# Latent attention on one core: values of four heads in one 512-column product, kept for all heads

## The diff under test

The value columns of the weights are laid out apart, as two chunks of 2 blocks by 512 columns (four heads each), loaded into slots 3 and 4 ahead of the first head; slot 1 then holds the keys alone, 256 columns instead of 512. TensorE does the value products of four heads with 512 moving columns into the accumulator banks, both groups within the first head, and ScalarE copies them into a new tile `v_all` that stays for all heads. Slots 3 and 4 of ffn0 are loaded behind all loads of the attention stage. On ScalarE the refill of slot 2 moves from ahead of the copy of the turned probabilities to behind it. The heads on TensorE are unrolled instead of looped; counts that other stages derive from the old semaphore are adjusted.

```diff
-        mla=Phase("mla", {0: MLA_QB * 256, 1: MLA_KVB * 256, 2: 1024}, HEADS, lagging=(2,)),
+        values=Phase("values", {3: 1024, 4: 1024}, 1),
+        mla=Phase("mla", {0: MLA_QB * 256, 1: MLA_KVB * P, 2: 1024}, HEADS, lagging=(2,)),
...
+    v_all = sb("v_all", [P, NT, D])
...
-        def rotated_values(j):
+        def rotated(j):
             if not (isinstance(j, int) and j == 0):
-                pe.wait_ge(h["vev"], j)
+                pe.wait_ge(h["roped"], j)
             project_t(pe, W[1][:, 0:TOK], 0, 256, P, (cqh, cql), MLA_QB).then_inc(used[0], 1)
+
+        def values(n):
+            chunk_ready(pe, ph["values"], 3 + n, 0)
             for t in range(NT):
                 for b in range(MLA_KVB):
-                    last = mm3(pe, W[1][:, TOK + t * P:TOK + (t + 1) * P],
-                               (ckh[:, b, t * P:(t + 1) * P], ckl[:, b, t * P:(t + 1) * P]),
-                               wslot(1, b * 256 + P, b * 256 + 256), b == 0, b == MLA_KVB - 1)
-            last.then_inc(used[1], 1)
+                    last = mm3(pe, acc[:, 2 * n + t, :], (ckh[:, b, t * P:(t + 1) * P], ckl[:, b, t * P:(t + 1) * P]),
+                               wslot(3 + n, b * 512, b * 512 + 512), b == 0, b == MLA_KVB - 1)
+            last.then_inc(used[3 + n], 1)
...
             if first:
-                rotated_values(1)
+                rotated(1)
+                values(0)
             pe.wait_ge(h["p"], i + 1)
             (transposes of the probabilities)
             if more and not first:
-                rotated_values(i + 1)
+                rotated(i + 1)
+            if first:
+                values(1)
             pe.wait_ge(h["ptev"], i + 1)
-            pe.wait_ge(h["vev"], i + 1)
+            if first:
+                pe.wait_ge(m["values"], 1)
             for b in range(NT):
-                last = pe.matmul(W[3][:, 0:TOK], v_sb[:, b, :], prob_t[:, b, :], start=(b == 0), stop=(b == NT - 1))
+                last = pe.matmul(W[3][:, 0:TOK], v_all[:, b, i * P:(i + 1) * P], prob_t[:, b, :], ...)
...
     mla_act, head(i):
             if more:
                 take_qk(i + 1)
-            if not first:
-                refill(split, ph["mla"], 2, i - 1)
+            if first:
+                act.wait_ge(used[3], ph["values"].base[3] + 1)
+                act.activation(v_all[:, :, 0:512], acc[:, 0:2, :], ACT.Copy).then_inc(m["values"], 1)
             act.wait_ge(h["pt"], i + 1)
             act.activation(prob_t[:], W[3][:].rearrange("p (b q) -> p b q", b=NT), ACT.Copy).then_inc(h["ptev"], 1)
+            if first:
+                act.wait_ge(used[4], ph["values"].base[4] + 1)
+                act.activation(v_all[:, :, 512:1024], acc[:, 2:4, :], ACT.Copy).then_inc(m["values"], 1)
+            else:
+                refill(split, ph["mla"], 2, i - 1)
...
     ahead of the first head, ScalarE and VectorE:
+        for n in range(2):
+            split(ph["values"], 3 + n, 0)
         refill of slots 0 and 1
...
     mla_dve:
         def rotate_queries(j):
-            dve.wait_ge(used[1], ph["mla"].base[1] + j + 1)
+            dve.wait_ge(used[0], ph["mla"].base[0] + j + 1)
             dve.tensor_tensor(qr_t[:], W[1][:, 0:TOK], cst("mla_rot"), ALU.mult).then_inc(h["roped"], 1)
-        def take_values(j):
-            ...
-            dve.tensor_copy(v_sb[:], W[1][:, TOK:2 * TOK].rearrange("p (t c) -> p t c", t=NT)).then_inc(h["vev"], 1)
...
     load_next:
+                    if p.name == "mla" and k in ph["values"].widths:
+                        continue
```

More of the change, by code:

```diff
@@ L84, in phases @@
             used[k] += p.count_of(k)
-    ph["down_a"].after, ph["down_b"].after, ph["mla"].after = [ph["down_b"]], [ph["mla"]], [ph["ffn0"]]
+    ph["down_a"].after, ph["down_b"].after = [ph["down_b"], ph["values"]], [ph["mla"]]
+    ph["values"].after, ph["mla"].after = [ph["mla"], ph["ffn0"]], [ph["ffn0"]]
     ph["ffn0"].after, ph["diff"].after, ph["diff_last"].after = [ph["diff"]], [ph["diff_last"], ph["ffn1"]], [ph["ffn1"]]
@@ L228, in lay_out @@
     uq = np.concatenate([uq, uq[..., 160:192], uq[..., 128:160]], 3)
-    chunks("mla", {0: uq, 1: heads(f["mla_w_ukv"][0], 256),
-                   2: rows(f["mla_w_o"][0])})
+    ukv = f["mla_w_ukv"][0].reshape(-1, HEADS, 2, P)
+    chunks("mla", {0: uq, 1: heads(ukv[:, :, 0].reshape(-1, D), P), 2: rows(f["mla_w_o"][0])})
+    chunks("values", {3 + n: heads(ukv[:, 4 * n:4 * n + 4, 1].reshape(-1, 512), 512) for n in range(2)})
     for layer in range(2):
@@ L792, in start_dve @@
         dve.tensor_scalar(mean[:, 2:4], mean[:, 0:2], EPS, None, ALU.mult).then_inc(m["mean"], 1)
-    m = sems("m", "keys sq mean root cn turned xh xl clear_krev rope_k qk")
+    m = sems("m", "keys sq mean root cn turned xh xl clear_krev rope_k values")
     pad(32)
@@ L943, in queries_keys @@
                 pe.wait_ge(m["xl"], 5)
-            project_t(pe, W[0][:, TOK:2 * TOK], 1, 256, 0, (ckh, ckl), MLA_KVB).then_inc(m["qk"], 1)
-        def rotated_values(j):
+            project_t(pe, W[0][:, TOK:2 * TOK], 1, P, 0, (ckh, ckl), MLA_KVB).then_inc(used[1], 1)
+        def rotated(j):
             if not (isinstance(j, int) and j == 0):
-                pe.wait_ge(h["vev"], j)
+                pe.wait_ge(h["roped"], j)
             project_t(pe, W[1][:, 0:TOK], 0, 256, P, (cqh, cql), MLA_QB).then_inc(used[0], 1)
+        def values(n):
+            chunk_ready(pe, ph["values"], 3 + n, 0)
             for t in range(NT):
                 for b in range(MLA_KVB):
-                    last = mm3(pe, W[1][:, TOK + t * P:TOK + (t + 1) * P],
-                               (ckh[:, b, t * P:(t + 1) * P], ckl[:, b, t * P:(t + 1) * P]),
-                               wslot(1, b * 256 + P, b * 256 + 256), b == 0, b == MLA_KVB - 1)
-            last.then_inc(used[1], 1)
+                    last = mm3(pe, acc[:, 2 * n + t, :], (ckh[:, b, t * P:(t + 1) * P], ckl[:, b, t * P:(t + 1) * P]),
+                               wslot(3 + n, b * 512, b * 512 + 512), b == 0, b == MLA_KVB - 1)
+            last.then_inc(used[3 + n], 1)
         def head(i):
@@ L973, in head @@
                 pe.wait_ge(h["ol"], i)
-                if isinstance(i, int) and i == 1:
+                if i == 1:
+                    pe.wait_ge(m["values"], 2)
                     rows_out(pe, 2, oh, ol, True, False).then_inc(used[2], 1)
@@ L987, in head @@
             if more and not first:
-                rotated_values(i + 1)
+                rotated(i + 1)
+            if first:
+                values(1)
             pe.wait_ge(h["ptev"], i + 1)
-            pe.wait_ge(h["vev"], i + 1)
+            if first:
+                pe.wait_ge(m["values"], 1)
             for b in range(NT):
-                last = pe.matmul(W[3][:, 0:TOK], v_sb[:, b, :], prob_t[:, b, :], start=(b == 0), stop=(b == NT - 1))
+                last = pe.matmul(W[3][:, 0:TOK], v_all[:, b, i * P:(i + 1) * P], prob_t[:, b, :], start=(b == 0), stop=(b == NT - 1))
             last.then_inc(h["pv"], 1)
         queries_keys(0)
[L996 to L1001, removed]
+        rotated(0)
+        for i in range(HEADS):
+            head(i)
         rows_out_end(pe, ph["mla"], 2, 2, oh, ol, (h["oh"], HEADS), (h["ol"], HEADS))
@@ L1007, in take_qk @@
         def take_qk(j):
-            act.wait_ge(m["qk"], j + 1)
+            act.wait_ge(used[1], ph["mla"].base[1] + j + 1)
             act.activation(q_sb[:], W[0][:, 0:TOK], ACT.Copy)
@@ L1042, in rotate_queries @@
         def rotate_queries(j):
-            dve.wait_ge(used[1], ph["mla"].base[1] + j + 1)
+            dve.wait_ge(used[0], ph["mla"].base[0] + j + 1)
             dve.tensor_tensor(qr_t[:], W[1][:, 0:TOK], cst("mla_rot"), ALU.mult).then_inc(h["roped"], 1)
-        def take_values(j):
-            if not (isinstance(j, int) and j == 0):
-                dve.wait_ge(h["pv"], j)
-            dve.tensor_copy(v_sb[:], W[1][:, TOK:2 * TOK].rearrange("p (t c) -> p t c", t=NT)).then_inc(h["vev"], 1)
         def head(i):
@@ L1072, in head @@
                 rotate_queries(i + 1)
-                take_values(i + 1)
             dve.wait_ge(h["oh"], i + 1)
@@ L1077, in mla_dve @@
         rotate_queries(0)
-        take_values(0)
+        for n in range(2):
+            split(ph["values"], 3 + n, 0)
         for k in range(2):
@@ L1284, in values @@
             if not (isinstance(j, int) and j == 0):
-                pe.wait_ge(h["vev"], j + DIFF_SEEN)
+                pe.wait_ge(h["vev"], j)
             project_t(pe, W[1][:, 0:TOK], 2).then_inc(used[2], 1)
@@ L1324, in result @@
             pe.wait_ge(h["ptev"], i + 1 + DIFF_SEEN)
-            pe.wait_ge(h["vev"], i + 1 + DIFF_SEEN)
+            pe.wait_ge(h["vev"], i + 1)
             for t in range(NT):
@@ L1358, in last_heads @@
             scores(a)
-            pe.wait_ge(h["vev"], a + 1 + DIFF_SEEN)
+            pe.wait_ge(h["vev"], a + 1)
             for k in range(2):
@@ L2517, in att_values @@
         if part == 0 and not is0(j):
```

(6 more changed lines are left out.)

## What the kernel has to compute

```python
ckv = rms_norm(ckv_kr[..., :MLA_KV_LORA], kv_norm_g)            # 256 wide
kv = (ckv @ w_ukv).reshape(b, s, H, MLA_NOPE + MLA_V)           # 128 + 128 of each head
k_nope, v = kv[..., :MLA_NOPE], kv[..., MLA_NOPE:]
sc = (einsum('bqhd,bkhd->bhqk', qn, k_nope) + einsum('bqhr,bkr->bhqk', qr, k_rope)) * scale
p = softmax(sc, -1)
return einsum('bhqk,bkhd->bqhd', p, v)                          # then @ w_o
```

## Baseline

| what | value |
|---|---|
| median of 3 runs | 1061.57 us (1061.19 to 1061.62) |
| the profiled execution, its span | 1058.9 us |
| TensorE busy | 1032.1 us, 97% of the span |
| VectorE, ScalarE, GpSimd busy | 669.7, 556.9, 414.2 us |
| chain that ended last | TensorE 89%, VectorE 4%, GpSimd 2%, ScalarE 2% |
| granted clock of TensorE, tenths of full speed | 9 in each of 40 slices |
| low half of a 1024-column slot, VectorE / GpSimd | 1.2 us / 2.4 us |
| last head, high half of slot 2 starts on ScalarE | 110.92 us |
| high half of ffn0's slot 3 starts, and lasts | 113.96 us, 1.05 us |
| first square of the stage's output starts | 115.85 us |

### Its profile

How to read it: one execution, slowest core, us unless ns; L and a number is a source line. 1 busy time by engine, 2 the same in 40 slices (tenths; PEclk the granted TensorE clock), 3 DMA queues, 4 the chain that set the end, 5 groups by cost and what they waited for, 6 DMA issues and landing times.

```text
span 1058.9 us, 21783 instructions
## 1 busy us (share of the span) xinstructions
PE 1032.1 (97%) x8214; PEld 948.2 (90%) x8214; DVE 669.7 (63%) x1102; ACT 556.9 (53%) x1010; POOL 414.2 (39%) x281
## 2 busy tenths in 40 slices
PE   9899999999999999899999999999999999999997
PEld 7799699999988998699999997899999999999996
DVE  4555767677666666776776756766676555554445
ACT  5455665555555554756555566644443355554443
POOL 1000234433352334334333454865754375533331
PEclk9999999999999999999999999999999999999999
DMA  8333466665543544266656534233213244446551
GB/s 327 122 116 129 134 216 187 197 196 173 172 173 104 162 134 144 98 217 196 198 178 205 171 102 158 102 121 114 87 61 120 81 138 152 150 138 217 190 179 48
DMA packets 45993, 161.75 MB, mean 153 GB/s; under 512 B 5233, under 2 KB 5489, under 8 KB 45809
## 3 DMA queue, kind: packets, MB, share of 16 engines
q1 hardware_dynamic: 44784, 156.79, 45.3%
q0 software_dynamic: 1152, 4.19, 1.2%
HBM read 159.91 MB, written 1.05 MB: 152 GB/s over the span
## 4 chain that ended last, share of the span: by engine, by line
PE 89%; DVE 4%; POOL 2%; ACT 2%; issue 1%; DMA 1%; DVEq 0%; SPq 0%; ACTq 0%
PE work L400 14%; PE work L402 14%; PE work L401 14%; PE work L1777 9%; PE acc L400 6%; PE acc L401 6%; PE acc L402 5%; PE work L2499 4%; PE work L2511 3%; PE acc L2511 2%; POOL low L369 1%; PE acc L2028 1%; PE acc L2042 1%; PE acc L2044 1%; PE work L992 1%
## 5 line engine op out<-in xcount | busy, mean ns | idle before, releaser
L369 DVE TENSOR_TENSOR low<-raw,high 128x1024 fp32r<-128x1024 f32 (+2 forms) x185 | 273.7, 1487 | 160.9 <-ACT high L357 160.7
L369 POOL TENSOR_TENSOR low<-raw,high 128x1024 fp32r<-128x1024 f32 x108 | 263.1, 2440 | 286.1 <-ACT high L357 283.6
L357 ACT ACTIVATE high<-raw 128x1024 fp32r<-128x1024 f32 (+2 forms) x293 | 299.7, 1031 | 41.4 <-DMA raw<-in_w_out 25.0
L400 PE MATMUL work<-xh,high 128*128 128x256 f32 (+1 forms) x1032 | 289.9, 281 | 1.8 <-DVE v_sb L1469 1.7
L401 PE MATMUL work<-xl,high 128*128 128x256 f32 (+1 forms) x1032 | 287.9, 279 | 0.0
L402 PE MATMUL work<-xh,low 128*128 128x256 f32 (+1 forms) x1032 | 287.8, 279 | 0.0
L400 PEld LDWEIGHTS work<-xh,high 128*128 128x128 f32 (+1 forms) x1032 | 193.2, 187 | 8.7 <-issue 6.6
L401 PEld LDWEIGHTS work<-xl,high 128*128 128x128 f32 (+1 forms) x1032 | 193.3, 187 | 1.7
L402 PEld LDWEIGHTS work<-xh,low 128*128 128x128 f32 (+1 forms) x1032 | 193.3, 187 | 0.2
L1227 POOL TENSOR_TENSOR h<-gelu,cv 128x256 f32<-128x256 f32 x44 | 50.6, 1149 | 198.7 <-ACT gelu L1148 87.9
L1777 PE MATMUL work<-xh,high 128*128 128x256 f32 x256 | 76.7, 300 | 0.0
(11 more groups left out here) (393 smaller groups left out, 2197.3 us busy)
## 6 DMA issues: line engine op xcount, KB each, us to landing
raw<-in_w_ffn SPq DMA_DIRECT2D x132, 512.0 KB, 4.3
raw<-in_w_out SPq DMA_DIRECT2D x39, 512.0 KB, 4.1
raw<-in_w_att SPq DMA_DIRECT2D x32, 512.0 KB, 4.0
raw<-in_w_diff SPq DMA_DIRECT2D x31, 512.0 KB, 4.3
raw<-in_w_gdn SPq DMA_DIRECT2D x24, 512.0 KB, 4.0
raw<-in_w_mla SPq DMA_DIRECT2D x8, 512.0 KB, 3.6
raw<-in_w_gdnz SPq DMA_DIRECT2D x8, 512.0 KB, 3.6
raw<-in_w_mla SPq DMA_DIRECT2D x8, 384.0 KB, 3.1
```

Source lines behind the costliest of these rows:

```text
L357: act.activation(high[k][:, 0:w], raw[k][:, 0:w], ACT.Copy).then_inc(high_done[k], 1)
L369: eng.tensor_tensor(low[k][:, 0:w], raw[k][:, 0:w], high[k][:, 0:w], ALU.subtract).then_inc(low_done[k], 1)
L400: pe.matmul(out, lhs[0], rhs[0], start=start, stop=False)
```

## On the chip

The kernel now needs 1.4% more time.

The changed kernel takes 1075.19 us (median of 4 runs, 1075.13 to 1075.66) against 1061.38 us before (4 runs, 1060.60 to 1061.62): ratio 1.0135, 95% interval 1.0120 to 1.0149. It is 13.8 us slower. The profiled executions have spans of 1073.2 and 1058.9 us, 14.3 us apart.

A forecast was written before the change was run, and what follows sets the result against it. The prediction took TensorE as the attention stage's busy engine but expected its 4.8 us saving not to reach the end; +2 (heads), +5 (start) and +4.5 (end) gave +11.5 us, hence 1073.0 us, range 1067.0 to 1078.5.

The forecast's parts named there:

- TensorE's saving: Attention stage: value products of eight heads fall from 10.3 to 5.5 us, 4.8 us saved on TensorE, not expected at the end.
- The loop of heads: Six heads: query rotation ends later, near 66.66 us, so the next scores come later: 0.35 us each, +2 us.
- The start: First head: TensorE waits some 2 us behind value low halves, plus value products and first outputs: +5 us.
- The end of the stage: Attention stage's end: ffn0's slot 3 loads late, its split precedes the squares, GpSimd's low half follows: +4.5 us.
- the clock as a risk: After the longer pause at the stage's end: a lower granted clock could add some time, no size given.
- The sum: Whole kernel: loop, start and end of the attention stage together cost +11.5 us; slower was given 0.92.
- The named way to the other side: Whole kernel: ScalarE and VectorE have slack for every wait, only TensorE's saving counts, 1056.8 us; faster was given 0.05.

## Looking back

### Why the prediction was right

The main cause, stated outright: the new value products do save TensorE time, and three waits of engines that work strictly in order cost more than four times as much. In six heads the scores wait for the rotation of the queries, which VectorE makes only behind the low half of the output weights. At the end of the stage ScalarE waits for the late weights of the next stage ahead of the squares of the norm. In the first head TensorE waits for a low half that stands behind those of the value weights. With the three waits taken away together the changed kernel took 1057.37 us, 3.8 us (0.38%) under the kernel before at 1061.12 us. Each taken away alone gave 8.6, 7.5 and 1.7 us back, in the order above, 17.8 us in all. So the 13.8 us lost are 17.8 us of waits less 4 us saved.

- **TensorE's saving, 10.3 us of value products against 5.5.** Right. It was predicted as 4.8 us. The new products take 5.7 us in the trace, so 4.6 us are saved; free of the three waits the kernel gained about 4, with a new wait of 0.8 us for the low half of an output. The Trainium skill bears on why half the columns had not cost half the time: the page "TensorE: Matmul & The Clock Gate", section "LDWEIGHTS (loading the stationary operand)", puts the nanoseconds of a weight load at its columns over 1.2, which for 128 columns is an estimate of 107 ns. In the trace before, weight loads of 128 columns start every 0.11 to 0.12 us, which agrees, while the single one is recorded as 0.19 us long, which does not; they overlap. Products follow each other every 0.11 us with 128 moving columns and every 0.12 us with 256. With 512 they take 0.23 us, so the long form does four times the columns of the short one in twice the time. That the weight load holds the narrow products at this pace is argued, not shown: no run changed it.
- **The loop of heads, +0.35 us in each of six although the products are gone.** Right: the heads as a whole became slower, as forecast, and the wait behind this is the largest of the three. In the kernel before, the chain from the key copy over the high half of slot 2 (the output weights) and its low half to the rotation of the next queries ended at 66.18 us, 0.28 us ahead of the scores at 66.46. Shortening TensorE's work beside that chain could win 0.28 us at most, not 1.3. Moving ScalarE's copy of the turned probabilities ahead made the chain 0.48 us longer. Heads went from 9.95 to 10.34 us on average ((112.74 - 61.06) / 5), +0.39. Putting the rotation ahead of the low half on VectorE made a head 8.80 us and gave 8.56 us back. Putting only ScalarE's order back left it at 9.86 us: with the old order the change gains 0.09 us per head, next to nothing. "PSUM — Partial Sum Buffer" of the Trainium skill, section "Engine vs sequencer instructions", calls the queues of ScalarE, VectorE and GpSimd strictly first in, first out. The trace agrees: VectorE is idle until 69.71 us and runs the rotation only at 70.86, behind the waiting low half, though its input was there near 69.05 us.
- **The start, +5 us.** Nearly right in sum, with an error in the working: the parts named (a wait of 2, value products of 5.5 less 2.6, and 1 us at the first outputs) add to 5.9 us, not 5. The low halves of both value slots stood ahead of the second head's weights and TensorE waited 1.8 us; splitting those weights first gave 1.74 us back. Scores of the second head came 3.65 us later, so beside the wait the value products made 1.9 us where 2.9 were reckoned. In part that is a wait of 0.69 us for the turned probabilities, which TensorE had in this head before and which the value products now fill. The first output products took about 0.6 us more, 4.2 us together. The traces of this kernel and its variants differ by up to 0.9 us in where the first scores start, so tenths are not to be read out of this term.
- **The end of the stage, +4.5 us.** Right in mechanism and too small in size: this is the term that was mis-sized, with 7.7 us measured (the shift grows from 6.54 to 14.26 us). Its own parts (issue at 114.5, 4.3 us to landing, 1.05 us for the split) put the squares at 119.85 us, +4.0, where 120.3 was written. The issue was right: 121.13 us less the shift of 6.54 is 114.6. Three things were missing or too small. The weights of slot 3 were the second load of a series, went out about 0.4 us after the first and took 5.8 us to land, not the median of 4.3, so on the old clock the squares started at 121.8 us, 1.5 us later than predicted. GpSimd's low half of slot 3 ended at 130.84 us, ahead of the root of the norm in its program, and with it the shift grew by 0.7 us from the squares to the transposes; the prediction named this low half but gave it no time of its own. And TensorE, idle for 6.76 us, came back at a granted clock of 0.53: the sixteen transposes took 3.94 us, where the two groups of eight took 1.44 and 1.32 us before, and up to ffn0's second product another 1.07 us was lost. The prediction had named the clock as a risk without a price. With the load early again, 7.45 us came back and the clock stayed at 1.00. That the load was late did no harm in itself: with the load as late and only the split moved behind the norm, the kernel took 1068.43 us, 6.8 us less.
- **The sum.** 11.5 us were predicted; 14.3 lie between the two traces and 13.8 between the medians. Ahead of the end of the stage the prediction had 7.0 us and the traces show 6.5; in it, 4.5 against 7.7. The named way to the other side, 1056.8 us if the other engines had slack for every wait, is what the kernel does once the three waits are gone (1057.37 us).

### What to carry to other kernels

Before work is taken from the busiest engine, look for the second chain that ends just ahead of it: here it ended 0.28 us ahead of the scores, so that 1.3 us of products fewer per head won 0.09 us with ScalarE's order as before, and 1.15 us once the rotation stood ahead of the low half. In an engine that works in order, put what others wait for ahead of what waits itself: in the changed kernel one exchange of two instructions was worth 8.6 us over six heads. When a load is moved later, look for the instruction that takes it and what stands behind that one; moving the taker is nearly as good as moving the load back (6.8 against 7.5 us).

### What the runs showed of the hardware

- A pause cost TensorE more than its length. After 6.76 us without work the granted clock was 0.53 in the 6 us that followed (136 to 142 us). After 4.05 us without work, in the run with ScalarE's order as before, it was 0.72 in such a stretch (131 to 137 us, the first product at 131.70). After 0.5 us it stayed at 1.00. From the first transpose to ffn0's second product the changed kernel took 5.64 us, the kernel before 4.57 us: about 1 us on top of the longer pause. How it divides between the length of the pause and the work before it was not tried.
- Loads of 512 KB issued close together landed later one after the other: of five within 2.35 us the first took 3.6 us from issue to landing, the second 5.8 and the slowest 8.1. Their number does not decide it alone: the second of a series took 6.0 us in a series of three (the next stage's loads early again) and 4.4 us in a series of five (ScalarE's order as before), and what does was not tried.
